# Causal mask on GpSimd, row sums in the score banks, and another order of projections ahead of attention

### What is the reference?

```python
q, k, v, f, g_fox, ... = jnp.split(jnp.einsum('btd,dn->btn', x, w_in), offs, axis=-1)
logf = jax.nn.log_sigmoid(f.astype(jnp.float32) + fox_bf)          # (B,T,12)
cum = jnp.transpose(jnp.cumsum(logf, axis=1), (0, 2, 1))
s = jnp.einsum('bqhd,bkhd->bhqk', q, k).astype(jnp.float32) * scale
s = s + cum[..., :, None] - cum[:, :, None, :]
s = jnp.where(k_pos[None, :] <= q_pos[:, None], s, NEG_INF)
p = jax.nn.softmax(s, axis=-1).astype(v.dtype)
o_fox = jnp.einsum('bhqk,bkhd->bqhd', p, v)                        # 12 heads x 128
y_fox = jnp.einsum('btc,cd->btd', o_fox * jax.nn.silu(g_fox), w_fox_out)
```

### What does the change do?

The causal mask is no longer added to the scores by a matmul of an identity with a mask; instead GpSimd's `affine_select` puts zeros into the diagonal 128 x 128 of `pt` after the exponential. Row sums go to a score bank instead of bank 6, one tile later, and the output of a block takes one of three banks (4, 5, 6) in turn. The copies of the gate input and of head 0's queries move from VectorE to ScalarE. Forget logits of all tokens are computed before the keys, queries and gates of token blocks 3 and 4 of head 0, which now surround the cumulative sum; the values of heads 2 and 3 and part of the keys of head 1 move into the pieces merged into heads 0 and 1. The value weights lie in contiguous rows of 256 (512 bytes), the sample tile comes earlier in a head, and its cache is loaded later for head 0.

```diff
@@ -270,7 +270,7 @@
         self.off += (nb + 63) // 64 * 64
         return t
 
-def merge_pieces(main, fill, share=0.97):
+def merge_pieces(main, fill, share=1.0):
     tm = sum(c for c, _, _ in main) * share
     tf = sum(c for c, _, _ in fill)
     done = 0.0
@@ -356,7 +356,12 @@
     bw = Bump(M, O_CW0)
     wkqg[0] = bw("wkqg0", [128, 16, 384], BF16, r_kw[0])
     r_vw = [[Res(f"vw{i}_{g}") for g in range(4)] for i in range(2)]
-    wvt = [bw(f"wv{i}", [128, 16, 268], BF16, r_vw[i]) for i in range(2)]
+    wvf = [bw("wv0", [128, 16 * 268], BF16, r_vw[0]), bw("wv1", [128, 16 * 256], BF16, r_vw[1])]
+
+    def wvt(g):
+        if g == 0:
+            return wvf[0][:].rearrange("p (c n) -> p c n", n=268)
+        return wvf[g % 2][:, 0:16 * 256].rearrange("p (c n) -> p c n", n=256)
     d_kw = [S.dmasem(f"kw{i}") for i in range(2)]
     d_vw = [S.dmasem(f"vw{i}") for i in range(2)]
     be = Bump(M, O_E)
...
@@ -449,9 +454,9 @@
         load_x(1, g, g + 2, S.dmasem(f"x1g{g}"))
     load_x(2, 0, 2, S.dmasem("x2a"))
     load_x(2, 2, 4, S.dmasem("x2b"))
+    load_x(4, 0, 4, S.dmasem("x4"))
     load_x(3, 0, 2, S.dmasem("x3a"))
     load_x(3, 2, 4, S.dmasem("x3b"))
-    load_x(4, 0, 4, S.dmasem("x4"))
     load_kw(1)
     load_vw(1)
 
...
@@ -535,16 +541,16 @@
             if tb < 4:
                 z = (4 * h + tb) % 5
                 qown[z] = (h, tb)
-                S.add(DVE, COPY(qT[z][:], banks[bk][:, 0:tn]), reads=[bankr[bk]], writes=[r_qT[z]])
+                S.add(ACT if h == 0 else DVE, COPY(qT[z][:], banks[bk][:, 0:tn]), reads=[bankr[bk]], writes=[r_qT[z]])
             else:
-                S.add(DVE, COPY(qs[h % 2][:], banks[bk][:, 0:tn]), reads=[bankr[bk]], writes=[r_qs[h % 2]])
+                S.add(ACT if h == 0 else DVE, COPY(qs[h % 2][:], banks[bk][:, 0:tn]), reads=[bankr[bk]], writes=[r_qs[h % 2]])
         return group(wmm(h, 1, tb), tn, evict, need=need)
 
     def silu_exp(bk, tn, dst, rdst):
         s = gei[0] % 2
         gei[0] += 1
         S.add(ACT, ACTF(ge[s][:, 0:tn], banks[bk][:, 0:tn], AF.Exp, scale=-1.0), reads=[bankr[bk]], writes=[r_ge[s]])
-        S.add(DVE, COPY(gr[s][:, 0:tn], banks[bk][:, 0:tn]), reads=[bankr[bk]], writes=[r_gr[s], bankr[bk]])
+        S.add(ACT, COPY(gr[s][:, 0:tn], banks[bk][:, 0:tn]), reads=[bankr[bk]], writes=[r_gr[s]])
         S.add(ACT, ACTF(ge[s][:, 0:tn], ge[s][:, 0:tn], AF.Ln, bias=1.0), reads=[r_ge[s]], writes=[r_ge[s]])
         S.add(ACT, ACTF(ge[s][:, 0:tn], ge[s][:, 0:tn], AF.Exp, scale=-1.0), reads=[r_ge[s]], writes=[r_ge[s]])
         S.add(POOL, TT(dst, gr[s][:, 0:tn], ge[s][:, 0:tn], ALU.mult), reads=[r_ge[s], r_gr[s]], writes=[rdst])
@@ -574,10 +580,12 @@
     for j in range(4):
         vs0[j][1](2 + j)
     run_all(k_group(0, 0) + q_group(0, 0) + g_group(0, 0))
-    for tb in range(1, 5):
-        for tc in range(tb * 4, min(tb * 4 + 4, 17)):
+    for tb in range(1, 3):
+        for tc in range(tb * 4, tb * 4 + 4):
             run_all(v_group(0, tc))
         run_all(k_group(0, tb) + q_group(0, tb) + g_group(0, tb))
+    for tc in range(12, 17):
+        run_all(v_group(0, tc))
 
 
     fl2 = ftm[:].rearrange("p a b -> p (a b)")
@@ -586,26 +594,22 @@
     S.add(DVE, TS(fl2, fl2, -1.0, ALU.mult), reads=[r_ftm], writes=[r_ftm])
     S.add(SP, DMA(O["fl_p"], ftm[:, 0:16, :]), reads=[r_ftm], dmasem=d_fl)
     S.add(SP, DMA(O["fl_s"], ftm[0:NS, 16, :]), reads=[r_ftm], dmasem=d_fl)
-    bridge = []
-    for tb in range(5):
-        bridge += k_group(1, tb)
-    for tc in range(9):
-        bridge += v_group(1, tc)
-    bridge1, bridge2, bridge3 = bridge[0:8], bridge[8:20], bridge[20:]
-    run_all(bridge1)
+    run_all(k_group(0, 3))
     for tc, (t0, tn) in enumerate(TCH):
-        bk, o = (4 + tc // 4, (tc % 4) * 128) if tc < 16 else (2, 0)
+        bk, o = (2 + tc // 4, (tc % 4) * 128) if tc < 16 else (6, 0)
         S.add(PE, TR(banks[bk][0:H, o:o + tn], ftm[0:tn, tc, :], identf[0:tn, 0:tn]),
               reads=[r_ftm, r_const], writes=[bankr[bk]])
     for i in range(4):
-        S.add(ACT, COPY(logfT[:, i * 512:(i + 1) * 512], banks[4 + i][0:H, :]), reads=[bankr[4 + i]], writes=[r_lf])
-    S.add(ACT, COPY(lcT[:, PAST:PAST + NS], banks[2][0:H, 0:NS]), reads=[bankr[2]], writes=[r_lc])
+        S.add(ACT if i % 2 == 0 else DVE, COPY(logfT[:, i * 512:(i + 1) * 512], banks[2 + i][0:H, :]),
+              reads=[bankr[2 + i]], writes=[r_lf])
+    S.add(ACT, COPY(lcT[:, PAST:PAST + NS], banks[6][0:H, 0:NS]), reads=[bankr[6]], writes=[r_lc])
 
     def SCAN(out, data1, n):
         return lambda e: e.tensor_tensor_scan(out=out, data0=ones1[0:H, 0:1].broadcast_to([H, n]), data1=data1,
                                                initial=0.0, op0=ALU.mult, op1=ALU.add)
     S.add(DVE, SCAN(cumP[:], logfT[:], NP), reads=[r_lf, r_one], writes=[r_cum])
     S.add(DVE, SCAN(cumS[:], lcT[:], PAST + NS), reads=[r_lc, r_one], writes=[r_cums])
+    run_all(q_group(0, 3) + g_group(0, 3) + k_group(0, 4) + q_group(0, 4) + g_group(0, 4))
     r_cscr = Res("cum_scr")
     r_cscs = Res("cum_scs")
     d_cscr = S.dmasem("cscr")
@@ -620,9 +624,9 @@
         else:
             S.add(SP, DMA(cqs[h % 2][:], cum_scr[h:h + 1, NP:NT].partition_broadcast(128)),
                   reads=[r_cscs], writes=[r_cqs[h % 2]], dmasem=d_cqs[h % 2])
+    run_all(k_group(1, 0))
     for tb in range(5):
         load_cq(0, tb)
-    run_all(bridge2)
     for c in range(16):
         S.add(PE, TR(banks[3][:, c * H:(c + 1) * H], cumP[:, c * 128:(c + 1) * 128], identf[0:H, 0:H]),
               reads=[r_cum, r_const], writes=[bankr[3]])
@@ -634,7 +638,7 @@
           reads=[bankr[3]], writes=[r_ncc])
     S.add(DVE, TS(ncc[0:NS, 24, :], banks[3][0:NS, 24 * H:25 * H], -1.0, ALU.mult),
           reads=[bankr[3]], writes=[r_ncc])
-    run_all(bridge3)
+    run_all(k_group(1, 1) + k_group(1, 2))
 
 
     M.free("logfT", "lcT", "cumP", "cumS")
@@ -647,7 +651,6 @@
     def load_cache(h):
         cast(kcT[:], I["ckT"][h], [r_kc], d_kc)
         cast(vc[:], I["cv"][h], [r_vc], d_vc)
-    load_cache(0)
     NST, NPT = 3, 7
     r_st = [Res(f"st{i}") for i in range(NST)]
     stmp = [bo(f"st{i}", [128, 512], F32, [r_st[i]]) for i in range(NST)]
@@ -672,13 +675,14 @@
         for tb in range(4):
             n = 4 * tb + 4
             for kc in range(n):
-                if tb == 3 and kc == 6:
+                if tb == 2 and kc == 5:
                     tiles.append((h, 4, 0, False, False))
                     tiles.append((h, 4, 1, False, True))
                 tiles.append((h, tb, kc, kc == 0, kc == n - 1))
     first_of.append(len(tiles))
+    obank = {}
     slots = {}
-    cnt = {"s": 0, "st": 0, "pt": 0, "ao": 0}
+    cnt = {"o": 0, "s": 0, "st": 0, "pt": 0, "ao": 0}
     later = []
 
     def take(what, n):
@@ -696,6 +700,10 @@
     def vslice(h, kc, n):
         p = (h // 2) % 2
         return vb[p][0:n, kc, (h % 2) * 128:(h % 2 + 1) * 128], r_vb[p][kc // 2]
+
+    def TRI(t, n):
+        return lambda e: e.affine_select(out=t, in_=t, pattern=[[1, n]], compare_op=ALU.is_ge, fill=0.0, base=0,
+                                         channel_multiplier=-1)
 
     def issue_S(i):
         h, tb, kc, first, last = tiles[i]
@@ -710,15 +718,14 @@
             t0 = tb * 512
             diag = kc >= 4 * tb
             n0 = (kc - 4 * tb) * 128 if diag else 0
-            S.add(PE, MM(banks[sb_][:, n0:512], k[:, kc * 128:(kc + 1) * 128], qT[z][:, n0:512], True, not diag),
+            S.add(PE, MM(banks[sb_][:, n0:512], k[:, kc * 128:(kc + 1) * 128], qT[z][:, n0:512], True, True),
                   reads=[r_kT[h % 2][kc // 4], r_qT[z]], writes=[bankr[sb_]])
-            if diag:
-                S.add(PE, MM(banks[sb_][:, n0:n0 + 128], identb[:, :], masknegb[:, :], False, True),
-                      reads=[r_const], writes=[bankr[sb_]])
             S.add(DVE, STT(stmp[st][:, n0:512], banks[sb_][:, n0:512], SCALE, cq[:, t0 + n0:t0 + 512], ALU.mult, ALU.add),
                   reads=[bankr[sb_], r_cq[tb]], writes=[r_st[st]])
             S.add(ACT, ACTF(pt[p][:, n0:512], stmp[st][:, n0:512], AF.Exp, bias=ncc[:, kc, h:h + 1]),
                   reads=[r_st[st], r_ncc], writes=[r_pt[p]])
+            if diag:
+                S.add(POOL, TRI(pt[p][:, n0:n0 + 128], 128), reads=[r_pt[p]], writes=[r_pt[p]])
         elif kc == 0:
             for c in range(8):
                 S.add(PE, MM(banks[sb_][:, c * NS:(c + 1) * NS], kcT[:, c * 128:(c + 1) * 128], qs[h % 2][:], True, True),
@@ -727,14 +734,13 @@
                   reads=[bankr[sb_], r_csd], writes=[r_st[st]])
             S.add(ACT, ACTF(pt[p][:], stmp[st][:], AF.Exp), reads=[r_st[st]], writes=[r_pt[p]])
         else:
-            S.add(PE, MM(banks[sb_][0:NS, 0:NS], k[:, NP:NT], qs[h % 2][:], True, False),
+            S.add(PE, MM(banks[sb_][0:NS, 0:NS], k[:, NP:NT], qs[h % 2][:], True, True),
                   reads=[r_kT[h % 2][4], r_qs[h % 2]], writes=[bankr[sb_]])
```

(62 more changed lines are left out.)

### What does the profiler show before the change?

One profiled execution on the slowest core, in us unless ns is written; L12 is line 12 of the kernel. 1 busy time (PEld: TensorE's weight loads), 2 busy tenths in 40 slices (PEclk: granted clock), 3 DMA queues, 4 the chain that ended last, 5 costly groups with the idle time before them and its releaser, 6 DMA issues.

```text
span 3470.2 us, 54169 instructions; the slowest of 8 cores (3448.9 to 3470.2 us)
## 1 busy us (share of the span) xinstructions
PE 3313.1 (95%) x18852; PEld 1656.4 (48%) x19202; DVE 1248.7 (36%) x2052; ACT 899.0 (26%) x1508; POOL 794.4 (23%) x841
## 2 busy tenths in 40 slices
PE   6889999999998999999999999999999999999997
PEld 3545555555544444444444444445554444444443
DVE  1387767677787221212211111111112222111465
ACT  0254545454554111111111111111113331111111
POOL 2222223222223212121210000222221113322233
PEclk9999999999999999999999999999999999999999
DMA  9544343433231221212124343766653115665543
GB/s 163 106 82 81 73 81 70 81 72 71 70 75 32 36 40 32 42 30 44 27 65 112 101 100 77 165 152 145 150 142 56 25 25 121 138 144 139 198 161 117
DMA packets 160657, 315.77 MB, mean 91 GB/s; under 512 B 32112, under 2 KB 67568, under 8 KB 155900
## 3 DMA queue, kind: packets, MB, share of 16 engines
q0 software_dynamic: 48192, 134.54, 23.7%
q1 hardware_dynamic: 112200, 177.76, 16.4%
HBM read 351.46 MB, written 95.32 MB: 129 GB/s over the span
## 4 chain that ended last, share of the span: by engine, by line
PE 88%; issue 3%; DMA 3%; DVE 3%; POOL 1%; ACT 1%; POOLq 0%; DVEq 0%; SPq 0%; ACTq 0%
PE bank L146 88%; DMA xT<-xTp 1%; DMA fv_p<-v 1%; DVE st L181 1%; DVE acc L173 1%; POOL aC L173 0%; DVE pt L173 0%; ACT ge L163 0%; POOL pt L169 0%; POOL ao L173 0%; DMA fk_p<-k 0%; DMA wcb<-wcM 0%; ACT sc L163 0%; ACT pt L163 0%; ACT rl L163 0%
## 5 line engine op out<-in xcount | busy, mean ns | idle before, releaser
L146 PE MATMUL bank<-xT,wcb 128*128 128x512 bf16 (+1 forms) x3757 | 716.4, 342 | 9.7 <-DMA wcb<-wcM 4.6
L146 PE MATMUL bank<-xT,cwb 128*128 128x512 bf16 (+1 forms) x3768 | 697.9, 342 | 15.1 <-DVE us L173 10.0
L146 PE MATMUL bank<-xT,wkqg 128*128 128x512 bf16 (+1 forms) x2828 | 595.7, 345 | 11.4 <-DMA wkqg<-wkqg 4.9
L173 DVE TENSOR_TENSOR mt<-bank,gt 128x512 f32<-128x512 f32 (+1 forms) x240 | 143.5, 598 | 1029.0 <-PE bank L146 918.4
L146 PEld LDWEIGHTS bank<-xT,cwb 128*128 128x128 bf16 x3840 | 325.5, 98 | 374.1 <-issue 16.6
L146 PEld LDWEIGHTS bank<-xT,wcb 128*128 128x128 bf16 x3840 | 327.1, 98 | 367.7 <-issue 9.5
L163 ACT ACTIVATE pt<-st,ncc 128x512 bf16<-128x512 f32 (+4 forms) x492 | 318.5, 649 | 454.1 <-DVE st L181 360.9
L163 ACT ACTIVATE gt<-bank,bm 128x512 f32<-128x512 f32 (+1 forms) x240 | 147.0, 613 | 964.9 <-PE bank L146 960.6
L146 PEld LDWEIGHTS bank<-xT,wkqg 128*128 128x128 bf16 x2880 | 240.5, 98 | 253.8 <-issue 19.1
L181 DVE SCALAR_TENSOR_TENSOR st<-bank,cq 128x512 f32<-128x512 f32 x480 | 290.0, 604 | 102.9 <-PE bank L146 91.4
L173 DVE TENSOR_TENSOR acc<-acc,pt 128x512 f32<-128x512 f32 (+3 forms) x396 | 281.9, 712 | 0.4 <-DVE st L181 0.3
(11 more groups left out here) (135 smaller groups left out, 2541.2 us busy)
## 6 DMA issues: line engine op xcount, KB each, us to landing
m_scr<-mt SPq DMA_DIRECT2D x128, 256.0 KB, 2.1
pv<-m_scr SPq DMA_DIRECT2D x128, 256.0 KB, 5.1
cwb<-wc POOLq DMA_DIRECT2D x12, 2048.0 KB, 16.0
wkqg<-wkqg POOLq DMA_DIRECT2D x11, 1536.0 KB, 17.2
mw<-wm POOLq DMA_DIRECT2D x16, 1024.0 KB, 13.2
x<-xp SPq DMA_DIRECT2D x16, 1024.0 KB, 6.9
y_p<-rr SPq DMA_DIRECT2D x16, 1024.0 KB, 4.8
wcb<-wcC POOLq DMA_DIRECT2D x16, 896.0 KB, 8.8
```

The source lines that it names most:

```text
L146: return lambda e: e.matmul(out, lhsT=lhsT, rhs=rhs, start=start, stop=stop)
L173: return lambda e: e.tensor_tensor(out=out, in0=in0, in1=in1, op=op)
```

### What were the times without the change?

| | |
|---|---|
| time, median of 3 runs | 3467.82 us |
| profiled execution, its own time | 3471.86 us |
| its span (slowest core; all: 3448.9 to 3470.2) | 3470.2 us |
| TensorE (PE) busy | 3313.1 us, 95% |
| VectorE (DVE) busy | 1248.7 us, 36% |
| ScalarE (ACT) busy | 899.0 us, 26% |
| GpSimd (POOL) busy | 794.4 us, 23% |
| share of PE in the chain that ended last | 88% |

### What was predicted before the run?

TensorE was taken to bound the kernel until about 1130 us, so PE savings there come off the end: 15 + 17 + 5 + 6 = 43 us, from 3467.8 to about 3425 us, range 3398 to 3455.

### Faster or slower?

About level: a run takes 0.32% less time than it did.

| | before | changed |
|---|---|---|
| ratio of the comparable runs | 1 | 0.9968, 95% interval 0.9957 to 0.9980 |
| median of all 9 runs | 3465.41 us | 3459.89 us |
| lowest run | 3461.2 us | 3450.35 us |
| profiled execution, its own time | 3471.86 us | 3459.89 us |
| its spans, mean of the 8 cores | 3458.1 us | 3446.9 us |

The medians hold some disturbed executions of both kernels; the ratio and what follows leave those out. The change makes the kernel faster by 0.3%, about 11 us, where 43 us were forecast.

The account below looks back on a forecast made before the run.

Parts of the forecast that it names:

- 22 us of PE's idle time: In attention: 17 us of PE's row-sum waits and 5 us behind the VectorE score operation should close.
- these 27 us: PE's waits, 200 to 1180 us, for GpSimd's (17.2 us) and VectorE's (10.2 us) half of the row sum; 17 should close.
- The 5 us for the VectorE score operation: PE's 29.1 us wait behind it should shrink by some 5 us, since the gate copies leave VectorE.
- The mask, forecast at 15 us: 204 mask matmuls removed from PE: 20 us if the 98 ns weight load sets the pace, taken as 15 us.
- the lookahead of three tiles: Between exponential and value matmul, it should cover the select on GpSimd; no size of its own given.
- 6 us were forecast ahead of attention: 80 to 160 us, PE idles 9.3 us; gates between projections and moved value work give perhaps 6 us.
- The way in which it might have ended slower: Select stuck in GpSimd's queue, row sums blocking scores: 0.5 us on 192 diagonal tiles, 96 us; slower given 0.10.
- three waits: PE's waits for GpSimd's (17.2 us) and VectorE's (10.2 us) row-sum halves and VectorE's score operation (29.1 us); 17 + 5 closing.

Follow-up runs that it names:

- both steps early: Changed kernel with a block's last step and the start of the next head's projections two tiles earlier; ratio 0.9924 (0.9892 to 0.9955), mean span 3428.5 us.

### Why 43 us were forecast and 11 us came

The forecast was 3425 us (3398 to 3455) with 0.82 for faster. The direction was right; the size was not: 0.3% where 1.2% was forecast, and the changed kernel's 3459.89 us lie above the range.

**The main cause: the first tiles of each head were left without projection work.** The change moves the last step of each attention block from 4 to 6 tiles after its last value matmul. The next head's query projection is held by the same threshold, which moves from tile 3 to tile 5 of the head, and as the list of projections is served in order, all behind it waits too. For three tiles PE has only dependent attention matmuls. Over heads 1 to 11 the first 8 tiles of a head lost 56.3 us to idling and a lower clock, against 16.0 us before: 40.3 us more. That ate what the change had closed just ahead of them: before, PE waited at each change of heads for a score that hung on VectorE, with no projection at hand, 26.4 us with its clock, and after the change 0.2 us. With the last step and the thresholds all put back by two tiles, and all else as changed, the kernel ran at 0.9924 of the time before (0.9892 to 0.9955) instead of 0.9968, and a head took 80.1 us instead of 82.5. With the last step put back but the thresholds left, it ran at 0.9966: it is the thresholds, worth 17.7 us of mean span between those two kernels (3446.0 against 3428.3 us). The threshold was also stricter than the data ask: the last step reads a gate buffer, not the query buffer, so the queries could have gone ahead; that kernel was not run.

**The step of the forecast that failed** is that 22 us of PE's idle time would close and come off the end, 17 of them by the step "One tile more of delay should close about 17 of these 27 us". PE's idle time and clock loss did not fall: in heads 0 to 11 they were 114.2 us before and 119.2 us after. The row-sum matmuls on core 1 idled 21.3 us before and 23.6 us after. In the first three blocks of a head the delay did its work (21.6 to 10.0 us over the heads 1 to 11), but the last block's row sums moved with it into the tiles without projections (7.4 to 18.4 us). The 5 us for the VectorE score operation were undersized where they stood, since a short score's wait of 22.5 us went to nothing, and then another score waited 21.4 us three tiles on. The forecast read the delay only as slack for the chain that it relaxes. What else had to wait for the same event, the thresholds that guard the buffers, stood in the diff and was given no term.

**The lower clock raised the price.** Before, 5.1 us were lost to it in those first tiles (7.1 us with the hole at the change of heads), after the change 15.7 us. At one head start PE was busy for 2.25 of 5 us, with gaps of at most 1.5 us, and the granted clock of the next 3.5 us was 0.54, nearly all of it at 1.2 GHz. With the queries there two tiles earlier PE was busy for 3.58 of 5 us and kept the full clock. The Trainium skill, page "TensorE: Matmul & The Clock Gate", section "Part 1: The HAM clock gate (the "warmup" mystery)", describes such a fall after little activity. The forecast had no term for the clock.

**The mask, forecast at 15 us, was worth nothing that shows.** The size was off first: a mask matmul occupied 0.05 us from its start to the next (204 in 10.6 us, worked out from its 128 columns at 0.421 ns), so its weight load of 98 ns was hidden. Then the select took its place in the chain of each diagonal tile, and the lookahead of three tiles did not cover it: PE waited 8.2 us for it. With the mask matmuls put back and the select taken out, a head took 82.6 against 82.5 us, and the ratio was 0.9948 (0.9915 to 0.9980) against 0.9968 (0.9957 to 0.9980); the mean spans are 3445.1 and 3445.9 us.

**The front was worth more than forecast.** 6 us were forecast ahead of attention; when head 2 begins, the changed kernel is 11.2 us ahead (291.1 against 302.3), and that is the whole gain of the change. 8.2 us of it is idle time in head 0 (15.5 to 7.3 us), which had only the queries and gates of head 1 to fill it and now has half of the values of heads 2 and 3 and two blocks of keys besides. How the rest splits among the order of projections, the queries' copies on ScalarE and the first masks was not measured apart.

**The way in which it might have ended slower**, a select stuck in GpSimd's queue and row sums that block the next score (3520 us), did not come. PE did wait 14.5 us for ScalarE's row-sum operation, a new wait that looks like its proof. But it sat in the empty tiles: with the projections there it was 0.5 us, and with the row sums in a bank of their own besides, that kernel ran no faster (0.9918 against 0.9924). A releaser's total says where a hole ends, not why there is a hole.

Summed up, as PE's time in heads 0 to 11: idle and clock 114.2 us before and 119.2 us after, and 10.6 us of masks gone, so 5.6 us; ahead of the first score 3.2 us more (idle 27.0 to 26.1, clock 9.7 to 7.4). That is 8.8 of the measured 11 us, on the cores whose records are complete.

### What carries over to other kernels?

When a step is put off to relax one wait, list everything that its completion frees, and follow each of those to the engine that bounds the kernel. Where filler work is served from a list in order, one entry with a condition holds all behind it; see that entries without a condition are at hand in the tiles where the dependent chain is longest, and that their own stores and buffers are free there. Add up idle time by the instruction that waits as well as by what released it: here three waits seemed to halve, while the row sums idled as long as before under a new releaser's name. Compare stages by when they begin: here a head took the same 82.5 us before and after, which told in one line that the gain lay elsewhere.

### What did the runs show of the hardware?

- At one head start no gap of PE was longer than 1.5 us, but several stood together: PE was busy for 2.25 of 5 us, and then the granted clock was 0.54 over 3.5 us.
- The projections listed with values first ran into the stores: beside a weight load (60% of the DMA engines' time) two stores of 256 KB took 15.2 us from issue to landing by their median, against a median of 2.9 us (1.9 to 11.6) for the value stores of the changed kernel, both on core 1, and VectorE stood 10.4 us for one.
- With both steps early, two of eight cores showed a mean granted clock of 0.981 and 0.982 against 0.989 to 0.994 on the others, and were 14 to 32 us longer. In their records two stretches, of some 20 and 136 us between 117 and 278 us, stand at 0.81 of full speed, which is neither of the two levels. The profile of the kernel before has none on any core, that of the changed kernel has shorter ones, of 4 to 15 us, on six cores; what sets them off no run here shows.
